# A gated delta mixer in a two-model float32 kernel: chunks of 128 tokens, norms folded into exponents, four interleaved inverse units

## The diff under test

The mixer is rewritten for all engines.

- Chunks have 128 tokens, so there are two chunks and one state instead of four chunks and three states.
- Queries and keys are no longer normed. The key norms are read off the diagonal of the key products, and their logarithms go into the bias of the exponential that makes the decay matrix. The query norm is folded into the epsilon of the output norm.
- The inverse has one level more (blocks of 1 to 64), but the first is written down directly. Six levels remain, in four units of four heads each. In four of the six levels the second factor is made by a transpose on VectorE and not by a product on TensorE. The masks are applied to the matrix ahead of the product, by GpSimd.
- Key products, decay sums and query products stand inside or behind the slots of the input projection. The memory attention stands between the levels of the inverse.
- The output projection starts with its two slots for the memory attention. The norm of the second chunk's outputs stands behind its first slot. The memory tokens, whose buffer the inverse now uses, are loaded again by GpSimd's queue after the inverse.

Cut to its core; removed lines, which are those of the listing above, are left out.

```diff
--- before.py
+++ after.py
...
 
 class GatedDelta:
@@ -303,33 +310,53 @@
...
+        self.k, self.q, self.v, self.z = (m.PROJ[:, 8 * n + 2:8 * n + 10, :] for n in range(4))
         self.qm = [m.PROJ[:, b, :] for b in (34, 35, 0, 1)]
...
+        self.E = [m.STATE[:, :, :], m.VNEW[:, :, :]]
+        self.work = [m.AR[1][:, 0:1024], m.AR[2][:, 1024:2048]]
...
@@ -673,125 +704,228 @@
     def gated_delta_mixer():
...
+        def key_products():
+            te.wait_ge(s.mv_copied, 1)
+            te.wait_ge(s.gdn_silu, 4)
+            for a in range(TT2):
+                for h in range(NH):
+                    x = g.k[:, h, g.tokens(a)]
+                    last = mm(tile(m.ACC[:, 2 * a + h // 4, :], h), x, x)
+                last.then_inc(s.gdn_keys, 1)
...
+        def spread(n):
+            def run():
+                a = 0 if n < 2 else 1
+                te.wait_ge(s.gdn_work, a + 1)
+                if n == 0:
+                    te.wait_ge(s.gdn_bias, 1)
+                else:
+                    te.wait_ge(s.gdn_decay, n)
+                mm(m.WRK[:, 3, :], m.c("later") if n < 4 else ones, g.work[a][:, (n % 2) * 512:(n % 2 + 1) * 512]
+                   ).then_inc(s.gdn_spread, 1)
+            return run
...
+        def query_products(a):
+            def run():
+                te.wait_ge(s.gdn_tiles, a + 1)
+                te.wait_ge(s.gdn_silu, 8)
+                for h in range(NH):
+                    last = mm(tile(m.ACC[:, 2 * a + h // 4, :], h), g.k[:, h, g.tokens(a)], g.q[:, h, g.tokens(a)])
+                last.then_inc(s.gdn_queries, 1)
+            return run
...
+        project(SLOTS["gdn_in"], bank_free, "mix0",
+                beside={1: raw_gates, 2: memory_values, 4: bias_rows, 5: key_products, 10: later_decay, 12: spread(1),
+                        13: spread(3), 14: spread_and(5, query_products(0)), 15: query_products(1)},
+                inside={12: spread(0), 13: spread(2), 14: spread(4)})
...
+        def products(level):
+            for i in range(INVERSES):
+                te.wait_ge(s.inverse, INVERSES * level + i + 1)
+                te.wait_ge(s.level_masked, INVERSES * level + i + 1)
+                if level == 0 and i == 0:
+                    te.wait_ge(s.gdn_intra, 1)
+                if level == 0 and i == 2:
+                    te.wait_ge(s.copied, COPIED["gdn_z"][1])
+                for h in range(4):
+                    last = mm(tile(g.main[i], h), tile(g.mask(level, i), h), tile(g.unit(g.TI, i), h))
+                last.then_inc(s.inv_product, 1)
+        def steps(level):
+            for i in range(INVERSES):
+                te.wait_ge(s.inv_copied, INVERSES * level + i + 1)
+                TT, PM = g.unit(g.TT, i), g.unit(g.PM, i)
+                if level == LEVELS - 2:
+                    if i == 0:
+                        te.wait_ge(s.kv_scaled, 3)
+                    if i == 2:
+                        te.wait_ge(s.turned_copied, 2)
+                    for h in range(4):
+                        mm(tile(g.other[i], h), tile(TT, h), tile(PM, h))
+                for h in range(4):
+                    last = mm(tile(g.main[i], h), tile(PM, h), tile(TT, h))
+                last.then_inc(s.inv_step, 1)
...
+        def turn(n, x, a):
...
+            last.then_inc(s.valued_out if a else s.mem_valued, 1)
+        products(0)
+        memory_scores(g.space, g.qm, 0).then_inc(s.scored, 1)
+        steps(0)
+        turn(0, g.v, 0)
+        products(1)
+        turn(1, g.v, 1)
+        steps(1)
+        turn_weights(0)
+        products(2)
+        memory_half(0)
+        steps(2)
+        turn(2, g.k, 0)
+        te.wait_ge(s.mem_half_out, 1)
+        memory_scores(g.space, g.qm, 1).then_inc(s.scored, 1)
+        products(3)
+        steps(3)
+        products(4)
+        turn_weights(1)
+        steps(4)
+        products(5)
+        memory_half(1)
+        steps(5)
...
+        def solve(a, q, rhs, bank):
+            te.wait_ge(s.inverse, done + 2 * a + q + 1)
+            for h in range(4):
+                at = 4 * q + h
+                last = mm(tile(bank, h), tile(g.unit(g.TT, 2 * a + q), h), rhs[:, at, g.tokens(a)])
+            last.then_inc(s.solved, 1)
...
+        def state(q, bank):
+            te.wait_ge(s.solved_out, q + 1)
+            for h in range(4):
+                last = mm(tile(bank, h), g.k[:, 4 * q + h, g.first], g.X[0][:, 4 * q + h, :])
+            last.then_inc(s.state_sum, 1)
...
+        def from_state(q, bank):
+            te.wait_ge(s.state, q + 1)
+            for h in range(4):
+                last = mm(tile(bank, h), g.k[:, 4 * q + h, g.second], g.state[:, 4 * q + h, :])
+            last.then_inc(s.from_state, 1)
...
+        def second_out(q, bank):
+            for h in range(4):
+                at = 4 * q + h
+                mm(tile(bank, h), g.state[:, at, :], g.QD[:, at, :], True, False)
+                last = mm(tile(bank, h), g.X[1][:, at, :], tile(g.unit(g.AT, 2 + q), h), False, True)
+            last.then_inc(s.o_sum, 1)
...
+        def out_norms(a, q, bank):
+            rows = slice(4 * q, 4 * q + 4)
+            mm(bank.rearrange("p (h t) -> p h t", h=4), ones, g.q[:, rows, g.tokens(a)], True, False)
+            te.wait_ge(s.o_squared, 2 * a + q + 1)
+            mm(bank.rearrange("p (h t) -> p h t", h=4), ones, g.v[:, rows, g.tokens(a)], False, True
+               ).then_inc(s.o_norms, 1)
...
+        first_out(0, m.ACC[:, 0, :])
+        state(1, m.WRK[:, 2, :])
+        first_out(1, m.ACC[:, 1, :])
+        te.wait_ge(s.inverse, done + 4)
+        from_state(0, m.WRK[:, 0, :])
+        from_state(1, m.WRK[:, 3, :])
+        for q in range(2):
+            te.wait_ge(s.rest, q + 1)
+            solve(1, q, g.v, m.WRK[:, 1 + q, :])
+        te.wait_ge(s.q_squared, 1)
+        out_norms(0, 0, m.ACC[:, 2, :])
+        out_norms(0, 1, m.ACC[:, 3, :])
+        for q in range(2):
+            te.wait_ge(s.solved_out, 3 + q)
+            second_out(q, (m.WRK[:, 0, :], m.WRK[:, 3, :])[q])
+        te.wait_ge(s.o_gated, 2)
+        te.wait_ge(s.o_rooted, 2)
+        def second_norms():
+            out_norms(1, 0, m.WRK[:, 1, :])
+            out_norms(1, 1, m.WRK[:, 2, :])
+        out_projection("out0", "ffn0", 4, {0: second_norms})
 
...
@@ -1165,89 +1296,150 @@
     def gated_delta_mixer():
...
+        def norms():
+            ac.wait_ge(s.gdn_norms, 1)
+            ac.activation(g.log, g.norms, ACT.Ln, bias=m.epsc[:, 0:1]).then_inc(*own.up())
+            ac.wait_ge(*own.now())
+            ac.activation(g.root, g.log, ACT.Exp, scale=0.5).then_inc(s.gdn_log, 1)
+        def decay(n):
+            ac.wait_ge(s.gdn_spread, n + 1)
+            if n < 4:
+                a, q = divmod(n, 2)
+                for h in range(4 * q, 4 * q + 4):
+                    last = ac.activation(g.E[a][:, h, :], m.WRK[:, 3, (h % 4) * P:(h % 4 + 1) * P], ACT.Exp,
+                                         bias=g.bias[:, a, h:h + 1])
+            else:
+                q = n % 2
+                last = ac.activation(g.grown[:, 4 * q:4 * q + 4, :], heads(m.WRK[:, 3, :], 4), ACT.Exp)
+            last.then_inc(s.gdn_decay, 1)
...
+        def products(level):
+            for i in range(INVERSES):
+                ac.wait_ge(s.inv_product, INVERSES * level + i + 1)
+                copy(g.unit(g.PM, i), g.main[i]).then_inc(s.inv_copied, 1)
...
+        def root(a, q, bank):
+            at = g.unit(g.rn, 2 * a + q)
+            ac.wait_ge(s.o_norms, 2 * a + q + 1)
+            ac.activation(at, bank, ACT.Ln, scale=1.0 / P, bias=m.epsc[:, 2:3]).then_inc(*own.up())
+            ac.wait_ge(*own.now())
+            ac.activation(at, at, ACT.Exp, scale=-0.5).then_inc(s.o_rooted, 1)
...
@@ -1609,127 +1802,200 @@
     def gated_delta_mixer():
...
+        def key_norms(n):
+            a, q = divmod(n, 2)
+            ve.wait_ge(s.gdn_keys, a + 1)
+            for h in range(4 * q, 4 * q + 4):
+                last = ve.scalar_tensor_tensor(g.E[a][:, h, :], m.ACC[:, 2 * a + q, (h % 4) * P:(h % 4 + 1) * P], 1.0, ident,
+                                               ALU.mult, ALU.mult, accum_out=g.norms[:, a, h:h + 1])
...
+        def tiles(a):
+            cols = slice(a * 1024, (a + 1) * 1024)
+            L, T = heads(g.LT[:, cols]), heads(g.TT[:, cols])
+            first = m.cst[:, CST["levels"][0]:CST["levels"][0] + P]
+            ve.wait_ge(s.gdn_decay, 2 * a + 2)
+            ve.tensor_tensor(L, heads(flat(m.ACC, 2 * a, 2 * a + 2)), g.E[a], ALU.mult).then_inc(s.gdn_tiles, 1)
+            ve.wait_ge(s.gdn_tiles, a + 1)
+            ve.tensor_tensor(T, L, over_rows(first), ALU.mult).then_inc(*own.up())
+            ve.tensor_tensor(g.E[a], g.E[a], over_rows(m.c("tri")), ALU.mult)
+            ve.wait_ge(*own.now())
+            ve.scalar_tensor_tensor(T, T, -1.0, over_rows(ident), ALU.mult, ALU.add).then_inc(*own.up())
+            ve.wait_ge(*own.now())
+            for i in (2 * a, 2 * a + 1):
```

(112 more changed lines are left out.)

611 lines of the change are left out of this document (283 added, 328 removed).

## What the kernel has to compute

```python
def l2norm(x):
    xf = x.astype(jnp.float32)
    return xf * lax.rsqrt(jnp.sum(xf * xf, axis=-1, keepdims=True) + EPS)
...
def gated_delta_rule_chunked(q, k, v, g, beta):
...
    C = GDN_CHUNK
    N = S // C
    q = (q.astype(f32) * dk ** -0.5).reshape(B, H, N, C, dk)
...
    gc = jnp.cumsum(g.astype(f32).reshape(B, H, N, C), axis=-1)
...
    diff = gc[..., :, None] - gc[..., None, :]
    decay = jnp.where(incl, jnp.exp(jnp.where(incl, diff, 0.0)), 0.0)
    kb = k * beta[..., None]
    L = jnp.where(strict, jnp.einsum('bhnid,bhnjd->bhnij', kb, k) * decay, 0.0)
    eye = jnp.eye(C, dtype=f32)
    T = lax.linalg.triangular_solve(eye + L, jnp.broadcast_to(eye, L.shape),
                                    left_side=True, lower=True, unit_diagonal=True)
    u = jnp.einsum('bhnij,bhnjd->bhnid', T, v * beta[..., None])
    w = jnp.einsum('bhnij,bhnjd->bhnid', T, kb * jnp.exp(gc)[..., None])
    a_intra = jnp.where(incl, jnp.einsum('bhnid,bhnjd->bhnij', q, k) * decay, 0.0)
    q_dec = q * jnp.exp(gc)[..., None]
    k_dec = k * jnp.exp(gc[..., -1:] - gc)[..., None]
    g_last = jnp.exp(gc[..., -1])

    def chunk_step(state, xs):
        u_n, w_n, a_n, qd_n, kd_n, gl_n = xs
        v_new = u_n - jnp.einsum('bhcd,bhde->bhce', w_n, state)
        o_n = jnp.einsum('bhcd,bhde->bhce', qd_n, state) + jnp.einsum('bhij,bhje->bhie', a_n, v_new)
        state = state * gl_n[..., None, None] + jnp.einsum('bhcd,bhce->bhde', kd_n, v_new)
        return state, o_n
...
def gdn_mixer(cols, conv_w, a_log, dt_bias, norm_w):
...
    qkv = jax.nn.silu(causal_dwconv(cols[..., :3 * wd], conv_w)).reshape(B, S, 3, H, dh)
...
    beta = jax.nn.sigmoid(b.astype(jnp.float32))
    g = -jnp.exp(a_log.astype(jnp.float32)) * jax.nn.softplus(a.astype(jnp.float32) + dt_bias.astype(jnp.float32))
...
    o = gated_delta_rule_chunked(heads(l2norm(q)), heads(l2norm(k)), heads(v.astype(jnp.float32)),
                                 heads(g), heads(beta))
    o = jnp.swapaxes(o, 1, 2)
    o = rms_norm(o, norm_w) * jax.nn.silu(z.astype(jnp.float32))
```

## Where the time went without the edit

| | us |
|---|---|
| median of three runs | 2354.42 (2352.4 to 2357.81) |
| the profiled execution, its own time | 2358.21 |
| its span in the profile | 2356.8 |
| PE busy | 2185.9 (93%) |
| DVE busy | 1454.0 (62%) |
| ACT busy | 1026.1 (44%) |
| POOL busy | 114.6 (5%) |
| chain that ended last, share of PE | 87% |

### Profiler output for the unedited kernel

One profiled execution on the slowest core, in us unless ns is written; L12 is line 12 of the kernel. 1 busy time (PEld: TensorE's weight loads), 2 busy tenths in 40 slices (PEclk: granted clock), 3 DMA queues, 4 the chain that ended last, 5 costly groups with the idle time before them and its releaser, 6 DMA issues.

```text
span 2356.8 us, 38778 instructions
## 1 busy us (share of the span) xinstructions
PE 2185.9 (93%) x16882; PEld 2096.7 (89%) x16894; DVE 1454.0 (62%) x2073; ACT 1026.1 (44%) x1566; POOL 114.6 (5%) x205
## 2 busy tenths in 40 slices
PE   7995987999998779999999999976999999999999
PEld 7983976999998559999999999864999999999999
DVE  5934643688854235988877877743666655555554
ACT  5640013544554234545544544533444544455443
POOL 0000000011000000111011011020000000000000
PEclk9996987999999679999999999987999999999999
DMA  5530001488744014887788788421476455433543
GB/s 224 198 124 0 1 1 72 170 313 302 261 171 169 0 54 170 306 305 284 259 309 303 255 305 303 161 108 37 178 250 260 161 197 180 189 132 143 179 185 138
DMA packets 74390, 433.55 MB, mean 184 GB/s; under 512 B 8419, under 2 KB 8563, under 8 KB 34284
## 3 DMA queue, kind: packets, MB, share of 16 engines
q1 hardware_dynamic: 46604, 329.85, 37.7%
q0 software_dynamic: 27328, 99.64, 12.1%
q10 hardware_dynamic: 288, 1.57, 0.2%
HBM read 429.97 MB, written 1.06 MB: 183 GB/s over the span
## 4 chain that ended last, share of the span: by engine, by line
PE 87%; DVE 8%; ACT 4%; issue 1%; DMA 0%; SPq 0%; ACTq 0%; DVEq 0%
PE WRK L454 57%; PE ACC L454 28%; DVE low L1433 2%; DVE AR L1455 1%; ACT AR L1146 1%; DVE AR L1597 1%; PE WRK L657 1%; DVE XL L1450 0%; ACT AR L981 0%; DVE MRING L1510 0%; ACT PROJ L981 0%; ACT high L981 0%; DVE tiny L1586 0%; DVE AR L1690 0%; DVE X L1489 0%
## 5 line engine op out<-in xcount | busy, mean ns | idle before, releaser
L454 PE MATMUL WRK<-XH,high 128*128 128x256 f32 x3320 | 950.5, 286 | 28.4 <-DVE XL L1450 27.4
L454 PE MATMUL WRK<-XL,high 128*128 128x256 f32 x3320 | 945.0, 285 | 0.0
L454 PE MATMUL WRK<-XH,low 128*128 128x256 f32 x3320 | 944.6, 285 | 0.0
L1433 DVE TENSOR_TENSOR low<-raw,high 128x1024 fp32r<-128x1024 f32 x618 | 728.7, 1221 | 289.7 <-ACT high L981 289.0
L981 ACT ACTIVATE high<-raw 128x1024 fp32r<-128x1024 f32 x618 | 617.6, 1048 | 272.9 <-DMA raw<-in_weights 143.0
L454 PEld LDWEIGHTS WRK<-XH,high 128*128 128x128 f32 x3320 | 642.9, 194 | 36.3 <-issue 27.6
L454 PEld LDWEIGHTS WRK<-XL,high 128*128 128x128 f32 x3320 | 643.0, 194 | 0.3
L454 PEld LDWEIGHTS WRK<-XH,low 128*128 128x128 f32 x3320 | 642.9, 194 | 0.0
L454 PE MATMUL ACC<-HIDH,high 128*128 128x256 f32 x1232 | 351.0, 285 | 1.1 <-DVE HIDL L1524 1.1
L454 PE MATMUL ACC<-HIDH,low 128*128 128x256 f32 x1232 | 348.6, 283 | 0.0
L454 PE MATMUL ACC<-HIDL,high 128*128 128x256 f32 x1232 | 348.6, 283 | 0.0
(11 more groups left out here) (258 smaller groups left out, 1917.4 us busy)
## 6 DMA issues: line engine op xcount, KB each, us to landing
raw<-in_weights SPq DMA_DIRECT2D x309, 1024.0 KB, 4.9
MRING<-in_wmod POOLq DMA_DIRECT2D x184, 512.0 KB, 5.0
cst<-in_cst SPq DMA_DIRECT2D x1, 1566.5 KB, 17.0
PROJ<-bias_line POOLq DMA_DIRECT2D x1, 1536.0 KB, 8.2
SIDE<-in_mem SPq DMA_DIRECT2D x4, 256.0 KB, 4.0
X<-in_x SPq DMA_DIRECT2D x1, 1024.0 KB, 12.0
SIDE<-in_ctx ACTq DMA_DIRECT2D x1, 1024.0 KB, 4.9
y<-X SPq DMA_DIRECT2D x4, 256.0 KB, 2.5
```

The costliest lines, as they stand in the source:

```text
L454: return te.matmul(out, lhsT, rhs, start=start, stop=stop, **kw)
L1433: last = ve.tensor_tensor(m.low[:, n % RAW, cols], m.raw[:, n % RAW, cols], m.high[:, n % HIGH, cols].bitcast(F32), ALU.subtract)
```

## Timing with the edit

New time over old: 0.9412, so faster.

The changed kernel took 2216.1 us (median of four runs, 2215.2 to 2219.55), the kernel before 2354.31 us beside it. The ratio is 0.9412, with a 95% interval of 0.9401 to 0.9424: 138 us faster. The profiled execution has a span of 2214.3 us, 142.5 us less than before.

What follows compares the result with a forecast made beforehand. TensorE was taken to set the end, waiting in a serial stretch between the projections: 49 + 15 + 4 + 20 + 19 + 4 = 111 us replace 240, plus 3 us from the clock, giving 2222 us, range 2200 to 2248.

Steps and rivals of the forecast that it cites:

- the serial stretch between the projections: Between input and output projection: 240 us without slot products, where TensorE waits; about 129 us gained, nearly all on the path.
- the inverse, with the memory attention and the turns in it, would be bound by TensorE: Six levels: 208 products, about 49 us, plus 15 us between them and 4 of stalls; VectorE and GpSimd stay below TensorE.
- The chain behind the inverse: After the inverse: solve, state, second solve, outputs and norms in a chain, costing about 20 us.
- Preparation in the slots: Input projection: key and query products and decay sums add about 16 us of TensorE work, perhaps 3 us of stalls.
- Norms of the second chunk: Inside the output projection: the second chunk's norms add 4 us.
- These four terms: Inverse with what stands between levels, chain behind it, work added to slots, second chunk's norms: 111 us in place of 240.
- the 3 us that had been added for the clock: With fewer gaps the clock should stay at 2.4 GHz, gaining 3 us more.
- The rival: In the inverse: VectorE and GpSimd disturb each other, 30 us and more a level; about 2375 us, chance of slower 0.02.

## Looking back

### Why the prediction was right

**The main cause.** In the kernel before, 242 us passed between the last slot of the input projection and the first of the output projection. In the last 240.0 of them TensorE was busy for 184.4 us, partly at the 1.2 GHz level. In the changed kernel 76.5 us pass there, with TensorE busy for 75.6 us at 2.4 GHz, and the slots ahead of it end 17.0 us later. Less work and a better order both carry this, less work the larger part. The kernel before took 2354 to 2357 us. Without its two norms it took 0.9826 of that. The changed kernel's work in a serial order (preparation behind the slots, memory attention behind the inverse, the inverse in two groups) took 0.959, 2258.3 us. The changed kernel took 0.9412. Of the 5.88% gained, less work is 4.10 (70%): the two norms 1.74 (43 us), and the shorter preparation, inverse and chunks 2.36 (56 us). The new order is the other 1.78 (42 us, 30%). The share of the norms was measured by leaving them out of the old order; in another order it could be another.

This division is a rough one, because the serial order is not quite the old one. On the one hand the kernel before had its memory attention between the chunk steps, where it took 13.2 us of TensorE's time, and not in a row of 29.7 us: some 16 of the 42 us were no gain over the old order (an estimate, by the difference). On the other hand the serial version keeps pieces of the new order. The turns of keys and values stand between its levels (2.7 us), where turning and scaling stood open for 12.3 us in the kernel without norms, the second chunk's norms stand inside the output projection (3 us), and the masks are made ahead of their level. That the two errors are of about one size is an estimate from the traces; no run separates them. And "less work" is less work for TensorE: of the 80 products fewer in the inverse, 64 became transposes on VectorE (16 transposes, 11.4 us, beside TensorE's work), and the masks went from VectorE to GpSimd.

The stages of the stretch in the profiled executions, in us, from the last slot product to the output projection:

| | before | before, no norms | new work, serial order | after |
|---|---|---|---|---|
| preparation | 73.8 | 50.7 | 33.6 | 17.1 |
| inverse | 74.5 | 74.2 | 55.5 | 59.7 |
| chunks, memory attention, output | 93.9 | 77.0 | 46.7 | 16.8 |
| sum | 242.2 | 201.8 | 135.8 | 93.6 |

The slots end at 155.7 us in the first three (155.6 without the norms). The last column is counted from the same 155.7 us, so its 17.1 us are slots and added work mixed, and its inverse holds the memory attention.

So, from the kernel without norms to the new work in serial order, the inverse is 18.7 us shorter, of which 80 products fewer at 0.223 us are 17.8; the preparation is 17.1 us shorter and the rest 30.3. These are 66 us in the profiled stages and 56 us in the medians. Some 3 us of the difference are the second chunk's norms, which stand behind the stretch in the new work; most of the rest is that the profiled execution of the serial version was 6 us faster than its median. The order then hides 16.5 us of preparation in the slots, and nearly all of the 29.7 us of the memory attention, for 4.2 us more in the inverse.

**That the serial stretch between the projections was the place: right.** The output projection starts 148.6 us earlier, and 142.5 us of that are left at the end of the span. The forecast took the end of the old slots 2.1 us too late (157.8 us for 155.7), which leaves its gain as it is but moves 2.1 us from "stretch" to "added in the slots".

**That the inverse, with the memory attention and the turns in it, would be bound by TensorE: right, a little dear.** Forecast were 49 us of products, 15 of memory attention and turns and 4 of stalls, 68 us in all; measured were 59.7. A product was priced at 0.24 us, from a group's length of 1.95 us for eight; that length includes the end of the last one. From start to start eight take 1.79 us, 0.223 us each, so 208 products take 46.5 us. The memory attention, the turns and what was left of waits took the other 13.2 us, for which 19 were forecast: TensorE waited less than 1 us in all. VectorE's 5.5 us and GpSimd's 5.1 us a level stay under TensorE's 7.1 us, as forecast with 5 and 4.7.

**The chain behind the inverse (solve, state, second solve, outputs, norms): 20 us forecast, 16.8 measured.** TensorE was busy for 16.4 of them, so its steps by halves of four heads left almost no wait open.

**Preparation in the slots: 16 us of TensorE work and 3 us of stalls forecast, 14.9 measured** from the point that the forecast counts from, 17.0 from the true end of the old slots. One wait shows there, 1.6 us for VectorE ahead of the first decay sum. With the preparation put behind the slots the kernel took 2233.4 us, 17 us more, because its chain of decay sums and exponentials then lies open for 33.9 us at a granted clock of 0.70.

**Norms of the second chunk: 4 us forecast, 2.6 given back** in the output projection.

**The sum, and the luck in it.** These four terms were 111 us in the forecast and came to 94.0 us, so each was somewhat dear. Of the 17 us, 3.5 were lost again further on, where nothing was forecast; the 3 us that had been added for the clock do not show as a term of their own; and another 4.3 us is the distance of the profiled spans (142.5 us apart) from the medians (138.2 us apart). So 2222 us were forecast and 2216.1 us measured. That the two lie 6 us apart and not 17 is luck: the other 11 us were set off by that term for the clock and by differences between executions of the size that kernels with the same work show there. The mechanism was right without it, and with all 17 us the time would have been 2205 us, still inside the range of 2200 to 2248 us.

**The rival, that VectorE and GpSimd would disturb each other so that every level waits: it did not come true.** The masks took 1.27 to 1.30 us each but for one of 1.53 and one of 2.28 us, and the transposes 711 or 712 ns in all sixteen cases. The disturbance exists, at 1 us an operation; it is told at the end.

**What the forecast did not see: how much the inverse hangs on its groups.** It priced a level at 32 products, 7.7 us. That holds only while groups overlap. With the new work in the serial order and all four units of a level bound together, the inverse took 75.8 us (with 2.7 us of turns), as long as the old one, which has 80 products more but whose two groups overlap; VectorE's updates of four units showed in waits of up to 2.8 us, and products after such a wait ran at the 1.2 GHz level, with a granted clock of 0.89 over the stage. In two pairs it took 55.5 us at full clock. The four units are not needed for that: in the changed kernel, two pairs took 2218.1 us and four free units 2216.1 us, which is the same within the intervals; all four bound took 2227.8 us.

**What stays open.** How much of the 138 us is the clock alone was not isolated: in the stretch it is higher where gaps are filled (0.70 with the preparation behind the slots, 1.00 with it inside them). Gaps are not the only thing before which it falls: in the slots of the changed kernel TensorE was busy throughout, with 32 products of only 16 columns at 57.7 to 61.8 us, and the granted clock was 0.50 from 61 to 67 us; the kernel before shows the same behind its products of that shape at 116.1 us. The 56 us of smaller work beside the norms are divided among the stages by the profile only, not by runs of their own.

### What to carry to other kernels

What is cut from a serial stretch between two dense stages comes off the end nearly whole (148.6 us there, 142.5 at the end): first cut the steps in it (about 70% of this gain), then put independent chains into the waits that are left, here the preparation into the slots and the softmax between the levels (about 30%). Before cutting products, count the other engine's chain a level against TensorE's, and keep at least two independent groups going; with all groups bound together, the inverse with 80 products fewer took 75.8 us, and the old one with two overlapping groups 74.5. Read what a placement costs at the start of the next dense stage, where all kernels have the same work behind it; the spans vary by several us more. Price repeated products from start to start, not by a group's length.

### What was not expected of the hardware

A multiplication of 4 elements a partition on VectorE took 1.07 and 1.18 us in the changed kernel, and 0.17 us in the kernel with the memory attention behind the inverse. The source view of that line, in the one and in the other:

```profile
L1932 DVE TENSOR_SCALAR tiny<-tiny x2: 1074/1124/1175, 179.5 to 206.6; 128x4 f32<-128x4 f32 x2
```

```profile
L1926 DVE TENSOR_SCALAR tiny<-tiny x2: 170/170/170, 224.9 to 241.3; 128x4 f32<-128x4 f32 x2
```

Where it was long, a mask was running on GpSimd. The timelines of VectorE and of GpSimd in the changed kernel:

```profile
179.49 1.18 DVE L1932 TENSOR_SCALAR tiny<-tiny 128x4 f32<-128x4 f32 x1
```

```profile
178.15 2.50 POOL L2265 TENSOR_TENSOR STATE<-AR,cst 128x512 f32<-128x512 f32 x2
180.60 2.51 POOL L2265 TENSOR_TENSOR VNEW<-AR,cst 128x512 f32<-128x512 f32 x2
...
183.62 5.97 POOL L2265 TENSOR_TENSOR AR<-AR,cst 128x512 f32<-128x512 f32 x4 [0.51 <-PE ACC L481]
```

The small operation ended at 180.67 us, with the mask that ended at 180.65 us. In the other direction, of the four masks that took 5.97 us and not 5.1, the last one, at 187.31 us, took 2.28 us; VectorE was multiplying two operands in SBUF for 1.27 us from 187.18 us. The transposes and the subtractions from PSUM beside the masks kept their times (711 to 712 ns, 648 to 689 ns). The Trainium skill, "SBUF — State Buffer", section "Who interferes with whom", says that VectorE and GpSimd hold a shared port for a whole instruction, that VectorE's scalar operations in a two-port mode and those with two SBUF inputs take part, and that "A DVE instruction with at most one SBUF input, outside the 2-port perf modes, does not contend with GpSimd". The trace agrees in all three: 1.18 us against 0.17 with an end at the end of the mask, a mask 1.0 us longer, and sixteen transposes of 711 to 712 ns; which mode VectorE used for the small operation, no trace here shows. Here it lengthened one wait of ScalarE for the maximum (3.7 us in all) by about 1 us, an estimate from 1.18 - 0.17, and cost TensorE nothing. Where the preparation stands behind the slots, it reached TensorE: there, in the version with the inverse in two groups, two products of SBUF operands on VectorE took 2.02 and 2.28 us in place of 1.22, two masks beside them 4.44 us in place of 2.51, and TensorE waited 1.1 us for one of these masks.
